# Unpadded keys in two tiles with 64-row scores, another bank plan for the query projections, one context norm at the front, and later layer-1 modulation

### What does this kernel compute?

```python
for l in range(DEPTH):                                   # DEPTH = 2, D_MODEL = 1024
    hp = _modulate(_rmsnorm(xp, norm_pre[l, 0]), ...)    # context, 2 sequences of 256 on a core
    hs = _modulate(_rmsnorm(xs, norm_pre[l, 0]), ...)    # latent, 2048
    if l % 2 == 0:
        op, os_ = _conv_mixers(hp, ...), _conv_mixers(hs, ...)
    else:
        qc, kc, vc, qm, ckv, kr = _attn_project(hp, ..., None)
        qcs, kcs, vcs, qms, ckvs, krs = _attn_project(hs, ..., lat_pos)
        # 8 query heads of 64 on 2 key heads of 64 (GQA), and 8 latent heads of 64 + 32 rotary
        # latent queries read 256 cached, 2048 latent keys; context queries their own 256
        op, os_ = _attn_merge(...), _attn_merge(...)
    xp = xp + gate * _rmsnorm(op, norm_post[l, 0])
    xs = xs + gate * _rmsnorm(os_, norm_post[l, 0])
    # then h = modulate(rmsnorm(x)); x = x + gate * rmsnorm(swiglu(h)), hidden 2816
```

### Which lines change?

- KG has two tiles instead of four and no zero rows: tile 0 holds head 0 in rows 0 to 63 and head 1 in rows 64 to 127, tile 1 the two exchanged. A GQA score is a matmul over 64 rows, at row 0 or 64. Four memsets on GpSimd and half of the KG adds go; the wait that kept a head's output from its query rows until the next head had read them goes too.
- The space saved takes the second set of the key rotation's tables, so that the x buffers are free earlier, and both loads of query tables are issued in the K half, ahead of the stores of the new cache.
- Q half: roles change banks (a2, n0 to n3, ast, r0, r1), part of the previous block's latent projections moves between a1 and a2, and VectorE orders its scale, swap and add steps differently. For latent blocks ScalarE, not VectorE, takes the values out of PSUM in the K half.
- Front: the two context sequences are normed as one block of 512, with one load of x; two conv weight loads move.
- Layer 1's modulation, computed within the first feed-forward, starts 18 ticks later and takes 3 ticks a chunk, not 4.

```diff
-    rk = [[sb(...) for j in range(4)] for i, at in enumerate((o, X0))]
+    rk = [[sb(...) for j in range(4)] for i, at in enumerate((o, o + 20480 + 2 * NK * 2))]
...
-    KG = sb("KG", [128, 4, NK], BF16, at=o)
+    KG = sb("KG", [128, 2, NK], BF16, at=o)
...
-    bqb = {... (("q0", 0), ("q1", 1), ("q2", 2), ("q3", 3), ("qst", 4), ("a0", 6), ("a1", 7), ("a2", 0),
-                ("n0", 1), ("n1", 2), ("ast", 3), ("n2", 4), ("n3", 5), ("r0", 1), ("r1", 2))}
+    bqb = {... (("q0", 0), ("q1", 1), ("q2", 2), ("q3", 3), ("qst", 4), ("a0", 6), ("a1", 7), ("a2", 4),
+                ("n0", 0), ("n1", 1), ("ast", 2), ("n2", 5), ("n3", 3), ("r0", 2), ("r1", 3))}
...
-    jobs = [(("in", b[0]), None, (0, 0), b) for b in CONV_BLOCKS]
+    jobs = [(("in", b[0]), None, (0, 0), b) for b in LAT_BLOCKS]
+    jobs.append((("in", 2048), None, (0, 0), (2048, 0, 1024, 512, 1)))
+    jobs.append((("in", 2304), None, None, CTX_BLOCKS[1]))
...
-    IN_GAPS = (10, 8, 8, 8, 4, 4)
+    IN_GAPS = (10, 8, 8, 8, 4)
...
@@ ffn, on TensorE and VectorE
-                    adas.push(idle(1), 12)
+                    adas.push(idle(1), 30)
                     for ng in range(24):
-                        adas.push(ada(1, ng), 4)
+                        adas.push(ada(1, ng), 3)
@@ Q half on TensorE
-            for c in (1, 2):
-                q_project("a%d" % c, wqa, c, ("qa", gt, c), qd, ("qa", gt, c))
+            q_project("a1", wqa, 1, ("qa", gt, 1), qd, ("qa", gt, 1))
             if bi:
...
                 for p in range(2):
                     latent_nope(bi - 1, p)
+            q_project("a2", wqa, 2, ("qa", gt, 2), qd, ("qa", gt, 2))
+            if bi:
+                for p in range(2, 4):
+                    latent_nope(bi - 1, p)
@@ scores
-                kt, q = KG[:, h // 4 * 2 + h % 2, :], QG[grp][:, p, lt:lt + n]
+                r0 = 64 * (h % 2)
+                kt, q = KG[r0:r0 + 64, h // 4 ^ h % 2, :], QG[grp][r0:r0 + 64, p, lt:lt + n]
@@ K half on ScalarE
+            if v == 0:
+                act.wait_ge(*km.at(("v", gt)))
...
+                for g in range(2):
+                    act.activation(VG[:, ...], pv[:, :, g, :], AF.Copy).then_inc(*ka.inc(("v", gt)))
@@ K half on VectorE
-            for g in range(2):
-                r0 = 64 * g
-                dve.tensor_tensor(KG[r0:r0 + 64, 3 * g, k0:k0 + n], tmpf[1][r0:r0 + 64, :n], tmpf[2][r0:r0 + 64, :n], ALU.add
-                                  ).then_inc(*kd.inc(("kdone", gt)))
+            dve.tensor_tensor(KG[:, 0, k0:k0 + n], tmpf[1][:, :n], tmpf[2][:, :n], ALU.add).then_inc(*kd.inc(("kdone", gt)))
@@ Q half on VectorE
-            for c0 in (0, 2):
-                q_scale(c0)
-                q_scale(c0 + 1)
-                if v == 0:
-                    q_swap(c0)
-                    q_swap(c0 + 1)
-                    q_add(c0)
-                    q_add(c0 + 1)
+            q_scale(0)
+            q_scale(1)
+            if v == 0:
+                q_swap(0)
+                q_swap(1)
...
+                q_add(0)
+            q_scale(2)
+            if v == 0:
+                q_add(1)
+            q_scale(3)
+            if v == 0:
+                q_swap(2)
+                q_swap(3)
             for c in (2, 0, 1):
                 latent_scale(c)
+            if v == 0:
+                q_add(2)
+                q_add(3)
@@ attention on VectorE
-            if who == "g" and h % 2 == 0:
-
-                dve.wait_ge(*sm.at(LAST_UNIT[j + 1]))
@@ GpSimd, K half
-        pool.memset(KG[64:128, 0, :], 0.0).then_inc(*vm1.inc("z0"))
-        pool.memset(KG[64:128, 2, :], 0.0).then_inc(*vm1.inc("z2"))
-        pool.memset(KG[0:64, 1, :], 0.0).then_inc(*vm1.inc("z1"))
-        pool.memset(KG[0:64, 3, :], 0.0).then_inc(*vm1.inc("z3"))
-        pool.wait_ge(*vm1.at("z3"))
         pool.memset(VG[:, :, 64:128], 1.0).then_inc(*vm1.inc("VG"))
@@ SyncE, front
-        for no in range(2, n_in):
-            load(no)
-            by_phase(no - 2)
+        load(2)
+        by_phase(0)
+        load(3)
+        by_phase(1)
+        load(4)
+        by_phase(2)
+        by_phase(3)
         by_phase(4)
@@ SyncE, K half
         rope_k(1536)
+        sp.wait_ge(*nt.at((jobs[last_pp - 2][0], 7)))
+        sp.wait_ge(*x_st[(last_pp - 2) % 2].at(jobs[last_pp - 2][0]))
+        for i in range(2):
+            rope_q(LAT_BLOCKS[i][0])
         rope_out(2304, 256)
...
-        for no in (last_pp - 2, last_pp - 1):
-            sp.wait_ge(*nt.at((jobs[no][0], 7)))
-            sp.wait_ge(*x_st[no % 2].at(jobs[no][0]))
-        sp.wait_ge(*kd.at(("rdone", 1536)))
-        sp.wait_ge(*kp.at(("r", 1536)))
-        for i in range(2):
-            rope_q(LAT_BLOCKS[i][0])
```

More of the change, by code:

```diff
@@ L382, in build_pass @@
     QG = [sb("QG%d" % i, [128, 4, 1280], BF16, at=o + i * 10240) for i in range(2)]
-    rk = [[sb("rk%d%d" % (i, j), [128, 512], F32, at=at + j * 2048) for j in range(4)] for i, at in enumerate((o, X0))]
+    rk = [[sb("rk%d%d" % (i, j), [128, 512], F32, at=at + j * 2048) for j in range(4)] for i, at in enumerate((o, o + 20480 + 2 * NK * 2))]
     krf = [sb("krf%d" % i, [128, 512], F32, at=at) for i, at in enumerate((S0 + 4096, o + 17920))]
@@ L417, in build_pass @@
     qab = [sb("qab%d" % i, [128, 3, 512], BF16, at=X0 + 25088 + i * 3072) for i in range(2)]
-    rpf = [sb("rpf0", [128, 512], F32, at=X0 + 23040), tpost[1]]
+    rpf = [sb("rpf0", [128, 512], F32, at=F0 + 20480 + 2 * NK * 2 + 8192), tpost[1]]
     def cat1(kc, grp, lt, n):
@@ L440, in build_pass @@
     bkv = {who: Banks((i,), book) for i, who in enumerate(("c0", "c1", "k", "kr", "v", "st"))}
-    bqb = {who: Banks((i,), book) for who, i in (("q0", 0), ("q1", 1), ("q2", 2), ("q3", 3), ("qst", 4), ("a0", 6), ("a1", 7), ("a2", 0),
-                                                 ("n0", 1), ("n1", 2), ("ast", 3), ("n2", 4), ("n3", 5), ("r0", 1), ("r1", 2))}
+    bqb = {who: Banks((i,), book) for who, i in (("q0", 0), ("q1", 1), ("q2", 2), ("q3", 3), ("qst", 4), ("a0", 6), ("a1", 7), ("a2", 4),
+                                                 ("n0", 0), ("n1", 1), ("ast", 2), ("n2", 5), ("n3", 3), ("r0", 2), ("r1", 3))}
     bz = Banks(range(5), book)
@@ L560, in build_pass @@
     job_no = {j[0]: i for i, j in enumerate(jobs)}
-    IN_GAPS = (10, 8, 8, 8, 4, 4)
-    n_in = len(CONV_BLOCKS)
+    IN_GAPS = (10, 8, 8, 8, 4)
+    n_in = 6
+    n_norms_in = 5
     def z_lat(g, d=0):
@@ L580, in odd, with parts_of @@
         return jobs[no][1] is not None and jobs[no][1][1] == 0 and (no - n_in) % 2 == 1
+    def parts_of(no):
+        _, sub_layer, _, (gt, grp, lt, n, v) = jobs[no]
+        if sub_layer is None and v:
+            return [(0, 1024, 0, 256), (1, 1024, 256, 256)]
+        return [(grp, lt, 0, n)]
     def nrs_of(no, part):
@@ L618, in h_key @@
     def h_key(l, s, gt):
+        if (l, s) == (0, 0):
+            return "in", min(gt, 2048)
         return {(0, 0): "in", (0, 1): (0, 0), (1, 0): (0, 1), (1, 1): (1, 0)}[l, s], gt
@@ L773, in pe_prog @@
         pe.wait_ge(*const_ok.at("all"))
-        for no in range(n_in):
+        for no in range(n_norms_in):
             side.push(norm_in(no), IN_GAPS[no])
@@ L786, in pe_prog @@
         for k in range(CONV_STEPS):
-            side.drain(6 if k == 4 else k + 1)
+            side.drain(k + 1)
             for (gt, grp, lt, n, v) in conv_h(k):
@@ L958, in pe_prog @@
             pe.matmul(ps[b][:, :n], blk64_b[:], sqb[0][:, 0, :n], start=True, stop=True).then_inc(*ks.inc(("k", gt)))
-            b = bkv["v"].take(("v", gt), kd, ("v", gt))
+            b = bkv["v"].take(("v", gt), kd if v else ka, ("v", gt))
             for u in bkv["v"].free:
@@ L1035, in pe_prog @@
             if bi:
-                for p in range(2, 4):
-                    latent_nope(bi - 1, p)
                 for c in range(2):
@@ L1147, in modulate @@
             act.wait_ge(*nt.at((key, c)))
-            act.activation(HB[grp][:, c, lt:lt + n], ntmp[c % 4][:, :n], AF.Identity, bias=B_(l, s, c, v), scale=1.0
-                           ).then_inc(*nh.inc((key, c)))
+            for g, l0, c0, m in parts_of(no):
+                act.activation(HB[g][:, c, l0:l0 + m], ntmp[c % 4][:, c0:c0 + m], AF.Identity, bias=B_(l, s, c, v), scale=1.0
+                               ).then_inc(*nh.inc((key, c)))
         def norm_in(no):
@@ L1296, in act_prog @@
         y_hist = []
-        act.wait_ge(*nhd.at((("in", 2304), 7)))
+        act.wait_ge(*nhd.at((("in", 2048), 7)))
         for n_ in range(21):
@@ L1373, in act_prog @@
             act.activation(krf_of(gt)[64:96, r0:r0 + n], ps[bkv["kr"].of[("kr", gt)]][64:96, :n], AF.Copy).then_inc(*ka.inc(("krf", gt)))
+            if v == 0:
+                act.wait_ge(*km.at(("v", gt)))
+                pv = ps[bkv["v"].of[("v", gt)]][:, 0:n].rearrange("p (t g d) -> p t g d", t=n // 128, g=2)
+                for g in range(2):
+                    act.activation(VG[:, 2 + gt // 128:2 + (gt + n) // 128, 128 * g:128 * g + 64], pv[:, :, g, :], AF.Copy
```

(64 more changed lines are left out.)

### What did one profiled run look like?

One profiled execution on the slowest core, in us unless ns is written; L12 is line 12 of the kernel. 1 busy time (PEld: TensorE's weight loads), 2 busy tenths in 40 slices (PEclk: granted clock), 3 DMA queues, 4 the chain that ended last, 5 costly groups with the idle time before them and its releaser, 6 DMA issues.

```text
span 2576.8 us, 39108 instructions; the slowest of 8 cores (2555.3 to 2576.8 us)
## 1 busy us (share of the span) xinstructions
PE 2365.2 (92%) x13152; PEld 1182.5 (46%) x13152; DVE 1141.0 (44%) x1692; ACT 1331.4 (52%) x1836; POOL 176.0 (7%) x254
## 2 busy tenths in 40 slices
PE   1879999899999999886799999999999899999997
PEld 0345545455554554543333333333345455555544
DVE  4422537632005421556655566777557621034204
ACT  2533448441125412554689999999967611132122
POOL 1000000111000000323300000000000000000000
PEclk9889999999999999988899999999999999999999
DMA  9652443999335842541100000000145643447512
GB/s 200 131 99 41 99 91 122 199 174 171 63 62 131 160 82 58 131 113 50 37 6 1 1 1 1 1 1 1 33 123 153 171 100 57 74 98 173 116 34 98
DMA packets 106414, 222.78 MB, mean 86 GB/s; under 512 B 15856, under 2 KB 40912, under 8 KB 105840
## 3 DMA queue, kind: packets, MB, share of 16 engines
q0 software_dynamic: 28640, 109.70, 25.7%
q1 hardware_dynamic: 77584, 110.58, 13.8%
HBM read 277.94 MB, written 43.06 MB: 125 GB/s over the span
## 4 chain that ended last, share of the span: by engine, by line
PE 79%; DVE 6%; DMA 5%; ACT 4%; issue 4%; POOL 1%; SPq 1%; DVEq 0%; ACTq 0%; POOLq 0%
PE psum L728 26%; PE psum L1067 10%; PE psum L1085 9%; PE psum L746 7%; PE psum L765 7%; PE psum L703 5%; PE psum L651 2%; DMA xblk<-x 2%; PE psum L815 2%; PE psum L800 2%; PE psum L1002 1%; PE psum L826 1%; PE psum L857 1%; DMA awb<-ada_w 1%; DVE ntmp L1890 1%
## 5 line engine op out<-in xcount | busy, mean ns | idle before, releaser
L728 PE MATMUL psum<-HB,wgu 128*128 128x512 bf16 (+1 forms) x4224 | 784.3, 347 | 0.0
L1462 ACT ACTIVATE pT<-psum 128x1024 bf16<-128x1024 f32 (+1 forms) x608 | 560.5, 999 | 34.4 <-PE psum L1067 26.4
L728 PEld LDWEIGHTS psum<-HB,wgu 128*128 128x128 bf16 x4224 | 414.3, 99 | 351.7 <-issue 13.6
L1584 DVE TENSOR_TENSOR actb<-psum,tmpf 128x512 bf16<-128x512 f32 (+1 forms) x264 | 158.7, 602 | 685.4 <-PE psum L728 608.7
L1218 ACT ACTIVATE tmpf<-psum 128x512 f32<-128x512 f32 (+1 forms) x264 | 137.5, 522 | 431.3 <-PE psum L728 430.8
L1890 DVE RECIPROCAL ntmp<-psum 64x512 f32<-64x512 f32 x80 | 268.4, 3355 | 155.9 <-PE psum L1085 155.1
L746 PE MATMUL psum<-actb,wdb 128*128 128x512 bf16 (+1 forms) x1056 | 190.7, 344 | 0.7 <-DVE actb L1584 0.7
L1067 PE MATMUL psum<-QG,KG 128*128 128x512 bf16 (+1 forms) x608 | 179.4, 376 | 8.8 <-ACT pT L1462 4.9
L1085 PE MATMUL psum<-pT,VG 128*128 128x512 bf16 (+1 forms) x608 | 178.7, 376 | 4.4 <-DVE QG L1901 4.4
L1085 PE MATMUL psum<-pT,VM 128*128 128x512 bf16 (+1 forms) x608 | 177.5, 373 | 4.3 <-DVE HB L1901 4.0
L1067 PE MATMUL psum<-HB,KM 96*128 96x512 bf16 (+1 forms) x608 | 176.9, 371 | 3.5 <-issue 1.7
(11 more groups left out here) (250 smaller groups left out, 2372.7 us busy)
## 6 DMA issues: line engine op xcount, KB each, us to landing
wgu<-wgu POOLq DMA_DIRECT2D x88, 512.0 KB, 7.7
x_scr<-xblk SPq DMA_DIRECT2D x12, 2048.0 KB, 8.1
xblk<-x_scr SPq DMA_DIRECT2D x12, 2048.0 KB, 21.2
xblk<-x SPq DMA_DIRECT2D x8, 2048.0 KB, 13.1
wdb<-wdn POOLq DMA_DIRECT2D x20, 704.0 KB, 7.6
awbx<-ada_w POOLq DMA_DIRECT2D x24, 512.0 KB, 13.6
wdl<-wdn POOLq DMA_DIRECT2D x12, 704.0 KB, 12.2
awb<-ada_w POOLq DMA_DIRECT2D x16, 512.0 KB, 14.0
```

Source lines behind the costliest of these rows:

```text
L728: i = pe.matmul(ps[b][:, :n], wgu[s][:, kc, half * 128:(half + 1) * 128], HB[gi][:, kc, lt:lt + n], start=(kc == 0), stop=(kc == 7))
L1462: act.activation(pT[u % 4][:, :, :n], psum[:, b:b + 2, :n], AF.Exp, scale=0.125 if HEADS[j][0] == "g" else 96.0 ** -0.5).then_inc(*pe_x.in ...
L1584: dve.tensor_tensor(actb[:, hc, lt:lt + n], ps[ffn_bank(l, gi).of[("u", l, hc, gt)]][:, :n], tmpf[t_i % 4][:, :n], ALU.mult).then_inc(*hid ...
```

### How fast was the old version?

| | |
|---|---|
| time, median of 3 | 2573.45 us (2571.75 to 2883.8) |
| the profiled execution | 2578.38 us; span of its slowest core 2576.8 us |
| spans of the 8 cores | 2555.3 to 2576.8 us, granted clock 0.971 to 0.981 |
| busy: PE, PEld, DVE, ACT, POOL | 92%, 46%, 44%, 52%, 7% |
| the chain that ended last | PE 79%, DVE 6%, DMA 5%, ACT 4%, issue 4%, POOL 1% |

### What happened to the run time?

New time over old: 1.0825, so slower.

The changed kernel took 2787.55 us, the median of 4 runs (2778.95 to 2791.99), against 2574.27 us of the kernel before: a ratio of 1.0825, 95% interval 1.0808 to 1.0843. It is 213 us slower.

What follows compares the result with a forecast made beforehand. The prediction took TensorE's work to fill nearly all the kernel, with ScalarE's exp pacing attention, so gains came only where TensorE waits: 7, 16, 6, 7 and 1 us, in sum 37 us, giving 2539 us (2512 to 2572).

Steps and rivals of the forecast that it cites:

- a 64-row score gains nothing: Attention: ScalarE's exp (552 of 580 us) and TensorE (564 of 580) are both nearly full, so 64-row scores gain 0.
- The way to lose that the prediction named: Attention: two turns in half of 608 units, 100 ns each, 61 us, half hidden: about 2570 us; slower had chance 0.04.
- K half and Q half: Stages where TensorE waits: gains from memsets 7 us, query tables 16 us, and bank plan and order 6 us.
- memsets: K half: four GpSimd memsets leave the chain of waits, 9.7 us, of which 7 us were counted as gain.
- query tables: Their load, 15.1 us of the chain, is hidden by earlier issue and the slow stretch behind shrinks: 16 us gain.
- bank plan and order: Rest of the Q half, TensorE busy 40 of 54 us: new banks and order may give back 6 us.
- Front: Front: one load of x, 8.6 us of the chain, and one norm go: 7 us gain.
- Later modulation of layer 1: Layer 1's modulation, within the first feed-forward, comes later: 1 us gain.

### Why was the prediction wrong?

The change makes the scores of the GQA heads 64 rows high; a unit is one step of scores, exp and values, and 304 of the 608 are GQA units. The prediction was 2539 us (2512 to 2572), most likely within 2% of before; it came to 2787.55.

**The step that failed: "a 64-row score gains nothing", counted as nothing lost either.** The prediction counted that the change leaves the matmul columns as they are, and took TensorE's time in attention as these columns at the clock of before. The main cause of the outcome is the clock: from the start of attention to 1717 us the granted clock was 0.50, 1.2 GHz, with TensorE busy 434.8 of 436 us in the window from 1264 to 1700, and the half with GQA heads took 525.3 us instead of 295.2. That it comes from the height of the scores alone is shown by the kernel before with nothing but 64-row scores: 2831.61 us against 2577.4, and by the changed kernel with 128-row scores: 2553.6 us. The kernel before with scores of 65 rows kept a clock of 1.00 and took 2576.93 us (one run), so matmuls of 64 and of 65 rows are treated as two kinds, and zero padding, which looks like waste, kept the full clock. With 64 rows in scores and values alike, so without turns between heights, the clock was still 0.50 for some 235 us (half of the keys left out, 2672.8 us in all); with turns added to 128-row scores it stayed at 1.00. So the low clock goes with the 64-row matmuls and not with the turns. The Trainium skill says (TensorE: Matmul & The Clock Gate, section What's actually happening) that the gate follows how busy the array has been recently and that activity releases it; the runs agree that activity releases it, and add that a TensorE whose records show no idle time can still stand at 1.2 GHz when half of its matmuls are 64 rows high. Why 64-row matmuls do this stays open.

**How it gets there.** Both kernels enter attention with idle gaps and a low clock: before, it was 0.50 at 1285 to 1290 us and 1.00 from 1300. The changed kernel fell at 1265 to 1270 us, and 64-row scores with 128-row values never raised it. It rose only with an additional pair of 128-row matmuls, one of those that prepare latent keys: on five cores with the first pair, on three with the second (at 1714.8 us on core 0), and behind it the same scores ran at 1.00. With a burst of 32 full-height matmuls early in attention the clock rose on all cores. On one it stayed, and that core finished at 2594.6 us; on the seven others it fell, each time right behind a gap of 0.87 or 0.90 us in TensorE's work, on five of them some 30 us after the burst. The kernel before has gaps of 1.07 us and keeps its clock.

**The way to lose that the prediction named** was the turn between 64-row and 128-row matmuls, with 100 ns each, half of it hidden behind ScalarE, and a total of 2570 us. The price held: a turn takes TensorE 0.09 to 0.10 us at full clock (0.53 us from the start of a pair of 512-column matmuls to the start of what follows, against 0.43 without a turn) and 0.11 us at half clock (a unit of 1.93 us against 1.71 without turns). Of the 55 us that the turns of the GQA half take at full clock 36 showed in the time, about two thirds (128-row work with two turns added to each GQA unit: 2610.94 us, against 2577.1 with the same small matmul at full height), and they left the clock at 1.00. The Trainium skill says (TensorEngine Tiling (Array Packing), section Key Properties) that changing the tiling mode drains the engine; the 0.1 us agree. So a 64-row score would have lost even at the full clock: 2553.6 and 36 give an estimate of 2590 us, not far from the 2594.6 of the core that kept its clock behind the burst. But turns explain only that part; the forecast stopped at them, had no term for the clock, and gave 4% to any loss over 2%.

**K half and Q half: 29 us forecast** (memsets 7, query tables 16, bank plan and order 6). From the first down projection of the first feed-forward to the first GQA score, the mean over the 8 cores fell from 618.2 us (658.9 to 1277.1) to 593.4 us (661.5 to 1254.9): 24.8 us. The load of the query tables is gone from the chain of waits. So are the memsets; how much of their time came back was not measured apart, as at their place the chain now runs through a weight load of 9.25 us:

```profile
1072.27 9.25 DMA wkr_s<-wkr
```

**Front: 7 us forecast,** for one load of x and one norm less. The convolution's second part starts at 163.3 us instead of 178.6 on core 0, and at 163.2 instead of 183.8 on core 7: 15 and 21 us, so the term was too small.

**Later modulation of layer 1: 1 us forecast as a gain. The front's gain was lost between the start of the first feed-forward and its down projection.** On core 0 the first feed-forward starts 15.1 us earlier and its down projection 12.9 us later, so 28 us go between them; in the mean of all cores the feed-forward starts 17.3 us earlier and the down projection 2.6 us later. The chain of waits in the changed kernel:

```profile
477.76 28.24 DMA xblk<-x
...
544.64 12.69 DMA awbx<-ada_w
...
594.77 12.41 DMA awbx<-ada_w
```

and its windows there:

```profile
429.00:524.00 95.00, 67.86 (x374) 35.34 (x375) 50.37 (x87) 40.95 (x61) 6.36 (x12) 0.84 0.64 147
524.00:669.00 145.00, 138.97 (x1061) 77.87 (x1059) 34.37 (x108) 30.95 (x59) 17.54 (x33) 0.99 0.92 167
```

TensorE idles 27 of 95 us, its clock 0.84, while one x load holds up a norm; before, on core 0, it idled 13 of 90 us at 0.96. Behind it the modulation weights come just as they are wanted, DMA at 0.92, and TensorE idles 6 us where it idled under 1. Whether the earlier front or the later modulation makes this wasn't tried apart; that it is one of the two, by these rows, is argued and not shown.

**What is left.** Without the 64-row scores, the other parts together gained 1.0% (0.9806 to 0.9987), 2553.6 us, 15 us over the forecast of 2539 and inside its range.

### What carries over to other kernels?

Padding a contraction from 64 to 128 rows cost TensorE no time here (a pair of 512-column matmuls takes 0.43 us either way at full clock where no turn lies between), and it can be what keeps the clock up: before taking zero rows out, ask at what clock the stage runs and what raised it there, and test the height by itself, as 65 rows in place of 64 did here. A matmul that others surround can change their speed, so price a changed form by the pace of its whole stage. And where a gap can cost the clock, as behind the burst here, eight cores differ, and the slowest sets the time.

### What did the runs show of the hardware that was not expected?

- TensorE, busy in every record, stood at a granted clock of 0.50 for some 450 us with 64-row scores between 128-row values; with 65-row scores it stood at 1.00 (1300 to 1400 us). Zeros in half of the 128 rows did no harm.
- The clock has a memory: the same alternation ran at 0.50 from the start of attention and at 1.00 behind a burst of 32 matmuls over 128 rows, on one core from 1325 to 1521 us without any latent step between.
- Behind that burst each of the seven falls came right behind a gap of 0.87 or 0.90 us in TensorE's work; the kernel with 128-row scores passed gaps of 1.07 us at 1.00.
- A turn between 64-row and 128-row matmuls takes 0.09 to 0.10 us at 2.4 GHz and 0.11 us at 1.2 GHz, on top of the columns, so it hardly depends on the clock.
- In one execution of one program eight cores ended between 2594.6 and 2771.0 us, by where each lost its clock.
